# Starting each layer of a two-layer decoder trunk: loads, semaphores and engine assignment in the first phase

## The chip, the cores and the metric

The kernel runs on one core of one Trainium2 chip. The metric is the device time of one execution in microseconds; of the kernel before, three executions were timed, and one more was taken with the hardware profiler.

## The reference

512 tokens of width 1024 go through two layers. All arithmetic is float32.

```python
for l in range(DEPTH):                     # DEPTH = 2
    h = rmsnorm(x, attn_norm[l])
    proj = h @ w_in[l]                     # 1184 columns for heads and latents, 2048 for gates
    ya = sliding_window_attention(...) @ w_oa[l]   # 8 heads, 2 kv heads, window 128, sinks
    yb = causal_block_attention(...) @ w_ob[l]     # low-rank q and kv, rotary part of the key
    x = x + (sigmoid(ga) * ya + sigmoid(gb) * yb) @ w_o[l]
    x = x + hier_moe(rmsnorm(x, ffn_norm[l]), ...) # best of 4 groups, then best 2 of its 8 experts
```

## The kernel before

The program has one instruction stream for each engine, written by hand, and semaphores between them; an engine works through its stream in order, so a wait holds up all that stands behind it. Tokens are tiled in four tiles (`tt`) of 128 rows; the width of 1024 in eight chunks (`k`) of 128.

**The first phase of a layer.** For each tile, `square` (ScalarE) sums x squared, `x_rstd` (GpSimd) turns the sum into 1/rms, `x_norm` (ScalarE) scales the rows, `x_T` (TensorE, eight transposes, and VectorE, two multiplies by the norm's gain) makes `hT`, the normed rows transposed. The gain is a column vector: small loads bring it to `colrows`, TensorE transposes them (L806), VectorE copies them to `cols`. The projection is done in three passes of a rounded float32 format: h is split by `x_hi` (ScalarE) and `x_lo` (VectorE) in `hT_hi` and `hT_lo`, and the 512 columns of weight chunk 0 by `c0_hi` (ScalarE) and `chunk_lo` (GpSimd) in `c_hi` and `c_lo`. `project_hi` is 16 matmuls (hT_hi and hT_lo on c_hi, L830 and L831), `project_lo` is 8 (hT_hi on c_lo, L839). TensorE's order is x_T(0), x_T(1), project_hi(0), x_T(2), project_hi(1), x_T(3), project_lo(0), project_hi(2), project_lo(1), project_hi(3) and on. Chunk 1 (512 columns) follows in the same way, with GpSimd for its `c_lo`, then the 160 columns of chunk 2 (`project_narrow`), whose slot also holds w_qb and w_kvb. In layer 0 ScalarE does `c0_hi` after its four pairs of square and x_norm; in layer 1 ahead of them.

**The loads.** SP issues them in order. A ring of six slots of 16 KB a partition takes weights: chunk 0, 1 and 2 in slots 0, 1 and 2; then, each when its slot is free, g0, w_oa, g2, g1, g3 and w_ob, in this order, then w_o. The gate products run between the attention's units; their counter is `gates_ps`. ScalarE rounds w_oa and w_ob (L677) late in the attention.

**The experts.** 32 experts run one after the other on gathered rows (L1196, L1218); their weights, 3 MB each, stream through six buffers that share the ring's memory. GpSimd gathers rows and scatters results to `y_rows` in DRAM (L1740).

**The boundary.** After the last expert GpSimd waits for the scatters and for chunk 0 of the next layer, then clears nearly all semaphores and raises `moe_done`; every engine waits for it before it begins layer 1. SP then loads the results (`load_y`, L390, 1 MB for each tile) and VectorE adds them to x (`combine`, L1252 and L1254), one step for each of the two experts of a token. The same add ends the kernel.

```python
                    if l + 1 < L:
                        pool.wait_ge(c_ld[0], 16 * (l + 2))
                        pool.dma_reset(sem_range)
                        pool.sem_clear(sem_range)
                    pool.sem_inc(moe_done, 1)
```

## Time and profile before

| what | value |
|---|---|
| median of three executions | 1403.81 us (1402.01 to 1405.63) |
| the profiled execution | 1401.0 us, its span 1399.2 us |
| TensorE (PE) matmuls, busy | 1188.8 us, 85% of the span |
| VectorE (DVE), ScalarE (ACT), GpSimd (POOL), busy | 39%, 32%, 24% |
| DMA | 287.82 MB, mean 206 GB/s |
| TensorE's mean granted clock | 0.937 of full speed |

The span runs from the first to the last instruction. Busy shares are averages over stages with different limits: in the experts' stages the DMA engines move 400 to 412 GB/s and TensorE waits for weights; elsewhere TensorE is nearly always at work. Times in the rows are microseconds from the start of the span. PEld is TensorE's weight load, SPq, ACTq and POOLq are the queues of the engines that issue transfers. In brackets stands how long the engine was idle before the row, and what ended that.

### The profile page before, as it was taken

Reading aid. Unit: us, or ns where it says so; the run is one execution under the profiler, and the core shown is the slowest. Engines: PE = TensorE matmul, PEld = TensorE weight load, DVE = VectorE, ACT = ScalarE, POOL = GpSimd, SP = SyncE. Lnnn points to the kernel's source line nnn. Section 1 sums busy time; section 2 is a strip of 40 time slices with the busy share of each in tenths; the row PEclk is TensorE's granted clock in tenths of the full one; section 3 lists DMA queues with packets and bytes.
Section 4 is the critical chain, followed back from the end, with each engine's and each line's share of the span. In section 5 each row is a group of like instructions: output and inputs, shape, how many; then the busy total and the mean of one; then the engine's idle time right before and its main releaser. Section 6 shows DMA issues by size and latency. Waiting matters only on the chain. (4 is left out here: it accounts for less than half of the span.)

```text
span 1399.2 us, 15132 instructions
## 1 busy us (share of the span) xinstructions
PE 1188.8 (85%) x5332; PEld 676.2 (48%) x5332; DVE 549.4 (39%) x1139; ACT 453.3 (32%) x1085; POOL 339.2 (24%) x340
## 2 busy tenths in 40 slices
PE   3889999989995999888459899999899859998772
PEld 3664454457773444323147545445577734442220
DVE  2436773348523222111163467533493332221113
ACT  5214453352120333223152235433530213332220
POOL 3622000007401232221145220000372013232210
PEclk9999999999995999999869999999999769999996
DMA  7250310121447999999821221101306469999995
GB/s 255 71 96 11 140 46 16 60 92 49 180 158 278 391 408 410 411 411 412 320 108 61 61 90 61 61 1 61 121 20 270 184 264 409 410 411 412 410 394 203
DMA packets 89434, 287.82 MB, mean 206 GB/s; under 512 B 16365, under 2 KB 21572, under 8 KB 80128
## 3 DMA queue, kind: packets, MB, share of 16 engines
q1 hardware_dynamic: 74432, 263.35, 49.3%
q0 software_dynamic: 10240, 16.82, 3.3%
q10 hardware_dynamic: 4672, 6.53, 1.3%
q8 instruction: 47, 0.77, 0.2%
q14 instruction: 43, 0.35, 0.1%
HBM read 278.78 MB, written 24.64 MB: 217 GB/s over the span
## 5 line engine op out<-in xcount | busy, mean ns | idle before, releaser
L1196 PE MATMUL bank<-expert_gate_up,xeT 128*64 128x512 f32 x1024 | 244.7, 620 | 41.8 <-DMA expert_gate_up<-w_exp_up_dram 38.8
L942 PE MATMUL bank<-hT,ring 128*128 128x512 f32 x512 | 253.4, 603 | 2.5 <-ACT gate_tanh L584 1.6
L1643 DVE TENSOR_TENSOR gu<-bank,gu_half 64x512 f32<-64x512 f32 x64 | 43.7, 683 | 341.9 <-ACT gu_half L753 341.9
L1196 PEld LDWEIGHTS bank<-expert_gate_up,xeT 128*64 128x64 f32 x1024 | 82.0, 142 | 194.8 <-issue 132.6
L1740 POOL DMA_INDIRECT y_rows<-y_expert,idx_scatter x64 | 64.8, 1013 | 325.0 <-ACT y_expert L773 272.5
L1218 PE MATMUL bank<-expert_down,heT 128*64 128x512 f32 x512 | 124.0, 601 | 9.1 <-issue 2.1
L1721 POOL TENSOR_TENSOR w_oab_lo<-ring,w_oab_hi 128x512 fp32r<-128x512 f32 x32 | 46.1, 1460 | 303.1 <-ACT w_oab_hi L677 303.1
L753 ACT ACTIVATE gu_half<-bank 64x512 f32<-64x512 f32 x64 | 38.0, 593 | 240.6 <-PE bank L1196 240.6
L942 PEld LDWEIGHTS bank<-hT,ring 128*128 128x128 f32 x512 | 83.9, 191 | 64.2 <-issue 58.7
L1735 POOL DMA_INDIRECT gathered<-h_rows,idx_gather x64 | 65.9, 1029 | 77.3 <-DVE idx_scatter L1634 48.1
L1446 DVE TENSOR_REDUCE unit_stats<-bank 128x1 f32<-128x128 f32 (+3 forms) x64 | 31.4, 491 | 125.2 <-PE bank L1001 125.2
L648 ACT ACTIVATE probs<-bank,unit_stats 128x128 f32<-128x128 f32 (+3 forms) x64 | 33.8, 528 | 102.3 <-DVE unit_stats L1447 102.3
L773 ACT ACTIVATE y_expert<-bank 128x512 f32<-128x512 f32 x64 | 38.2, 597 | 76.0 <-PE bank L1218 76.0
L830 PE MATMUL bank<-c_hi,hT_hi 128*128 128x512 f32 x128 | 53.9, 421 | 9.4 <-ACT c_hi L500 7.6
L1218 PEld LDWEIGHTS bank<-expert_down,heT 128*64 128x64 f32 x512 | 36.6, 136 | 52.3 <-issue 52.3
L1079 PE MATMUL bank<-oabT_hi,w_oab_hi 128*128 128x512 f32 x128 | 51.9, 405 | 10.1 <-DVE oabT_lo L1472 5.1
L1079 PE MATMUL bank<-w_o_hi,mergedT 128*128 128x512 f32 x128 | 51.5, 402 | 3.3 <-DVE mergedT L1500 3.3
L831 PE MATMUL bank<-c_hi,hT_lo 128*128 128x512 f32 x128 | 52.4, 409 | 0.0
L1676 POOL TENSOR_TENSOR st<-st,minus_half 128x1 f32<-128x1 f32 (+3 forms) x40 | 50.8, 1270 | 3.3
L1081 PE MATMUL bank<-oabT_hi,w_oab_lo 128*128 128x512 f32 x128 | 51.3, 401 | 0.0
L1080 PE MATMUL bank<-oabT_lo,w_oab_hi 128*128 128x512 f32 x128 | 51.2, 400 | 0.0
L1684 POOL TENSOR_TENSOR c_lo<-ring,c_hi 128x512 fp32r<-128x512 f32 x32 | 44.4, 1410 | 28.0 <-ACT c_hi L500 13.9
(193 smaller groups left out, 1957.7 us busy)
## 6 DMA issues: line engine op xcount, KB each, us to landing
expert_gate_up<-w_exp_gate_dram SPq DMA_DIRECT2D x64, 1024.0 KB, 18.2
expert_gate_up<-w_exp_up_dram SPq DMA_DIRECT2D x64, 1024.0 KB, 22.2
expert_down<-w_exp_down_dram SPq DMA_DIRECT2D x64, 1024.0 KB, 21.8
ring<-w_in_dram SPq DMA_DIRECT2D x12, 2048.0 KB, 8.0
ring<-w_o_dram SPq DMA_DIRECT2D x4, 2048.0 KB, 11.0
y_loaded<-y_rows SPq DMA_DIRECT2D x8, 1024.0 KB, 8.9
ring<-w_oa_dram SPq DMA_DIRECT2D x4, 1024.0 KB, 12.2
ring<-w_ob_dram SPq DMA_DIRECT2D x2, 2048.0 KB, 8.0
```

What stands on the lines that cost most here:

```text
L830: pe.matmul(bank[i % 4][:, :], hT_hi[:, k, ts], c_hi[c][:, k, :], start=k == 0, stop=False)
L831: pe.matmul(bank[i % 4][:, :], hT_lo[:, k, ts], c_hi[c][:, k, :], start=False, stop=False)
L942: ins = pe.matmul(b[:, :], w[:, k, col:col + P], hT[:, k, :], start=k == 0, stop=k == KD - 1)
L1079: pe.matmul(out_, w_hi, x_hi, start=first, stop=False)
L1080: pe.matmul(out_, w_hi, x_lo, start=False, stop=False)
L1081: return pe.matmul(out_, w_lo, x_hi, start=False, stop=last)
L1196: ins = pe.matmul(bank[2 + e % 2][n * SLOTS:(n + 1) * SLOTS, :], xeT[:, e % 2, c, n * SLOTS:(n + 1) * SLOTS], w[:, n * 4 + c], start=c == ...
L1218: ins = pe.matmul(bank[6 + e % 2][n * SLOTS:(n + 1) * SLOTS, :], heT[:, e % 2, k, :], dn_w[s][:, k, n * 512:(n + 1) * 512], start=k == 0, ...
L1676: return pool.tensor_tensor(dst, dst, minus_half[:, 0:n], ALU.pow)
L1721: ins = pool.tensor_tensor(wab_lo[z][:, :, m * P:(m + 1) * P], wab_tile(z, m), wab_hi[:, m % 2, z, :, :].bitcast(F32), ALU.subtract)
L1735: pool.indirect_dma_start(gath[:, j, :], None, h_dram, bass.IndirectOffsetOnAxis(idx_g[:, e:e + 1], 0), bounds_check=2 * T - 1, oob_is_err ...
L1740: pool.indirect_dma_start(y_dram, bass.IndirectOffsetOnAxis(idx_s[:, e:e + 1], 0), ye[:, j, :], None, bounds_check=4 * T - 1, oob_is_err=F ...
```

## The change

The first phase of a layer is arranged anew in five ways.

- **Semaphores.** Those of the first phase are no longer among the cleared ones; their waits count on through the layers. GpSimd raises a new one, `scattered`, when the scatters are done, and SP waits for that alone before `load_y`. GpSimd clears the rest after the four rstds of layer 1, and the engines wait for `moe_done` at later places: TensorE after x_T(3), VectorE and ScalarE after their part of the first phase, SP after its loads.
- **Places.** Chunk 0 goes to slot 1, its low part over it, its high part to slot 2; chunk 1 to slot 0. Chunk 2 has a place of its own at 128 KB, `rope_tmp` goes to 48 KB. Towards layer 1, chunk 0 is loaded first, chunk 1 second, and chunk 2 after the y loads. The gates' loads change slots and order: g0, g2, g1, g3, w_ob, w_oa.
- **Queues at the start.** x comes first on SP's queue; the constants and the column rows go by ScalarE's queue; chunk 0 comes in two halves; the seven small broadcasts follow on SP's queue behind it, and for layer 1 ahead of its chunk 0.
- **Layer 0.** VectorE does `x_norm`. ScalarE does its four squares first, and `c0_hi` in two halves between the `x_hi`.
- **Layer 1.** VectorE, in place of GpSimd, makes the low part of chunk 0 (`c0_rest`), ahead of the combines; the second half of combine(2) goes behind `x_lo(0)`, combine(3) behind `x_lo(1)`.

TensorE's wait for `hT_hi` and `hT_lo` is now one for each half tile, the column rows go to bank 4.

```diff
-        c_hi = [at("c0_hi", [P, KD, 512], F32R, 128 * K), at("c1_hi", [P, KD, 512], F32R, 48 * K)]
-        c_lo = [at("c0_lo", [P, KD, 512], F32R, 0), at("c1_lo", [P, KD, 512], F32R, 16 * K)]
+        c_hi = [at("c0_hi", [P, KD, 512], F32R, 32 * K), at("c1_hi", [P, KD, 512], F32R, 48 * K)]
+        c_lo = [at("c0_lo", [P, KD, 512], F32R, 16 * K), at("c1_lo", [P, KD, 512], F32R, 0)]
+        CAT = [1, 0]
...
-                sp.dma_start(cst[:, :], consts).then_inc(cst_ld, 16)
                 for tt in range(TT):
                     sp.dma_start(X[:, tt, :], x[0, tt * P:(tt + 1) * P, :]).then_inc(yl[tt], 16)
-                load_rows(0)
                 load_c0(0)
+                load_small(0)
                 load_c1(0)
...
                     sp.wait_ge(pj, 2 * TT)
+                    load("g2", (k_view(0, 512), w_in_cols(l, C_GATE + 1024, 512)))
+                    sp.wait_ge(p2_rope, TT)
+                    load("g1", (k_view(3, 512), w_in_cols(l, C_GATE + 512, 512)))
+                    sp.wait_ge(gates_ps, 4)
+                    load("g3", (k_view(2, 512), w_in_cols(l, C_GATE + 1536, 512)))
+                    sp.wait_ge(gates_ps, 8)
+                    load("wob", (k_view(0, 1024, 0, 4), w_ob[l].rearrange("(k p) n -> p k n", p=P)))
+                    sp.wait_ge(gates_ps, 12)
                     oa = w_oa[l].rearrange("(g j d) n -> g d j n", g=2, j=4)
                     load("woa", *[(k_view(3, 1024, 0, 4)[g * AD:(g + 1) * AD], oa[g]) for g in range(2)])
...
                     if l + 1 < L:
                         load_rows(l + 1)
-                        sp.wait_ge(yp, EXP - 4 + CREDIT)
+                        load_small(l + 1)
+                        sp.wait_ge(gu, EXP - 4 + CREDIT)
+                        load_c0(l + 1)
+                        sp.wait_ge(gu, EXP - 1 + CREDIT)
                         load_c1(l + 1)
-                        sp.wait_ge(gu, EXP - 1 + CREDIT)
-                        load_c0(l + 1)
-                        load_c2(l + 1)
-
-                    sp.wait_ge(moe_done, l + 1)
+
+                    sp.wait_ge(scattered, l + 1)
                     for tt in range(TT):
                         load_y(tt)
+                    if l + 1 < L:
+                        load_c2(l + 1)
+                        sp.wait_ge(moe_done, l + 1)
+                        sp.sem_inc(entered, 1)
...
             def _(act):
+                act.dma_start(cst[:, :], consts).then_inc(cst_ld, 16)
+                for dst, src in col_rows(0):
+                    act.dma_start(dst, src).then_inc(rows_ld, 16)
                 for l in range(L):
...
+                    if l == 0:
+                        for tt in range(TT):
+                            square(tt)
+                        x_hi(0)
+                        for k in range(4):
+                            c0_hi(k)
+                        x_hi(1)
+                        for k in range(4, KD):
+                            c0_hi(k)
+                        x_hi(2)
+                        x_hi(3)
+                    else:
+                        for k in range(KD):
+                            c0_hi(k)
+                        square(0)
+                        x_norm(0)
+                        square(1)
+                        x_norm(1)
+                        x_hi(0)
+                        square(2)
+                        x_norm(2)
+                        x_hi(1)
+                        square(3)
+                        x_norm(3)
+                        x_hi(2)
+                        x_hi(3)
                         act.wait_ge(moe_done, l)
...
                     x_T(3)
+                    if l > 0:
+                        pe.wait_ge(moe_done, l)
+                        pe.sem_inc(entered, 1)
                     project_lo(0)
...
+                    def c0_rest(k):
+                        dve.wait_ge(c0_h, l * KD + k + 1)
+                        dve.tensor_tensor(c_lo[0][:, k, :], slot(CAT[0])[:, k * 512:(k + 1) * 512],
+                                          c_hi[0][:, k, :].bitcast(F32), ALU.subtract).then_inc(c0_l, 1)
+
+                    def x_norm(tt):
+                        dve.wait_ge(rs_x, tt + 1)
+                        dve.tensor_scalar(xn[:, tt, :], X[:, tt, :], stats[:, 4 + tt:5 + tt], None,
+                                          ALU.mult).then_inc(xn_ok, 1)
...
+                    if l == 0:
+                        x_norm(0)
+                        x_norm(1)
+                        x_T(0)
+                        x_norm(2)
+                        x_lo(0)
+                        x_norm(3)
+                    else:
+                        for k in range(KD):
+                            c0_rest(k)
+                        combine(0, l - 1)
+                        combine(1, l - 1)
+                        combine(2, l - 1, range(1))
+                        x_T(0)
+                        x_lo(0)
+                        combine(2, l - 1, range(1, 2))
+                    x_T(1)
+                    x_lo(1)
                     if l > 0:
...
+                        combine(3, l - 1)
                     x_T(2)
                     x_lo(2)
                     x_T(3)
...
                     else:
-                        for k in range(KD):
-                            chunk_lo(0, k)
-                            if k in (3, 5, 6, 7):
-                                x_rstd((3, 5, 6, 7).index(k))
+                        for tt in range(TT):
+                            x_rstd(tt)
+                        pool.dma_reset(sem_range)
+                        pool.sem_clear(sem_range)
+                        pool.sem_inc(moe_done, 1)
...
-                    if l + 1 < L:
-                        pool.wait_ge(c_ld[0], 16 * (l + 2))
-                        pool.dma_reset(sem_range)
-                        pool.sem_clear(sem_range)
-                    pool.sem_inc(moe_done, 1)
+                    pool.sem_inc(scattered, 1)
```

## Rows read from the trace of the kernel before

**Rows 1.** Timeline, start of layer 0: start us, duration us, engine, line, operation, count.

```profile
14.81 0.28 PE L806 MATMUL bank<-cst,colrows 27*128 27x27 f32 x1 [14.81 <-DMA gainA<-a_k_norm_dram]
...
25.58 4.26 ACT L500 ACTIVATE c_hi<-ring 128x512 fp32r<-128x512 f32 x8
26.27 10.90 POOL L1684 TENSOR_TENSOR c_lo<-ring,c_hi 128x512 fp32r<-128x512 f32 x8 [1.78 <-ACT c_hi L500]
...
26.34 0.77 PE L830 MATMUL bank<-c_hi,hT_hi 128*128 128x512 f32 x1 [7.64 <-ACT c_hi L500]
...
36.85 2.07 PE L839 MATMUL bank<-c_lo,hT_hi 128*128 128x512 f32 x8
```

**Rows 2.** Loads by line at the start: x, chunk 0, ScalarE's fifth (issued 3.47).

```profile
L394 SPq DMA_DIRECT2D x_rows<-x_dram x4: 417/540/1078, 1.2 to 3.2; - x4
...
DMA to landing us min/median/max: 6.8/8.2/8.9
...
L378 SPq DMA_DIRECT2D ring<-w_in_dram x1: 477/477/477, 6.6 to 6.6; - x1
...
DMA to landing us min/median/max: 13.5/13.5/13.5
...
DMA to landing us min/median/max: 8.8/8.8/8.8
```

**Rows 3.** Groups by line and form, 0 to 60 us: busy us, mean ns | idle.

```profile
L1278 DVE TENSOR_TENSOR hT<-bank,cols 128x512 f32<-128x512 f32 x8 | 5.2, 686 | 10.3 <-PE bank L814 10.3
...
L518 ACT ACTIVATE hT_hi<-hT 128x512 fp32r<-128x512 f32 x8 | 4.9, 628 | 9.0 <-DVE hT L1278 9.0
...
L512 ACT ACTIVATE xn<-x_rows,stats 128x1024 f32<-128x1024 f32 x4 | 4.6, 1147 | 3.9 <-POOL stats L1676 3.9
...
L507 ACT ACTIVATE xn<-x_rows 128x1024 f32<-128x1024 f32 x4 | 4.2, 1044 | 2.6 <-DMA x_rows<-x_dram 2.6
```

**Rows 4.** The same view of VectorE over the whole span.

```profile
L1462 DVE TENSOR_SCALAR probs<-probs,unit_stats 128x512 f32<-128x512 f32 x16 | 7.8, 487 | 0.6
```

**Rows 5.** Stretch 26 to 28: busy of PE, PEld, DVE, ACT, POOL; PEclk, DMA.

```profile
26.00:28.00 2.00, 1.66 (x4) 1.42 (x5) 0.00 (x0) 2.00 (x5) 1.73 (x2) 0.50 1.07 403
```

**Rows 6.** Timeline, boundary of the layers.

```profile
686.78 0.98 POOL L1740 DMA_INDIRECT y_rows<-y_expert,idx_scatter  x1 [2.03 <-issue]
...
696.38 2.08 SPq L390 DMA_DIRECT2D y_loaded<-y_rows  x4
...
702.88 1.83 DVE L1252 SCALAR_TENSOR_TENSOR x_rows<-y_loaded,weights,x_rows 128x1024 f32<-128x1024 f32 x1 [5.68 <-DMA y_loaded<-y_rows]
...
718.21 0.77 PE L830 MATMUL bank<-c_hi,hT_hi 128*128 128x512 f32 x1 [1.74 <-issue]
...
729.21 2.07 PE L839 MATMUL bank<-c_lo,hT_hi 128*128 128x512 f32 x8
```

**Rows 7.** Last three scatters and layer 1's chunk 0, by line, with landings.

```profile
L1740 POOL DMA_INDIRECT y_rows<-y_expert,idx_scatter x3: 982/982/982, 675.8 to 686.8; - x3
...
DMA to landing us min/median/max: 5.6/5.7/6.0
...
L378 SPq DMA_DIRECT2D ring<-w_in_dram x1: 6811/6811/6811, 671.3 to 671.3; - x1
DMA to landing us min/median/max: 21.3/21.3/21.3
```

**Rows 8.** Chain that ended last, end of the kernel: start, us, what.

```profile
1374.20 2.89 DMA y_rows<-y_expert,idx_scatter
1377.36 2.48 issue
```

**Rows 9.** Timeline, end of the kernel: the first combine.

```profile
1384.80 1.28 DVE L1252 SCALAR_TENSOR_TENSOR x_rows<-y_loaded,weights,x_rows 128x1024 f32<-128x1024 f32 x1 [15.38 <-DMA y_loaded<-y_rows]
```

**Rows 10.** Timeline, layer 0: w_ob issued, w_oa first read.

```profile
254.96 0.37 SPq L405 DMA_DIRECT2D ring<-w_ob_dram  x1
...
290.51 1.15 ACT L677 ACTIVATE w_oab_hi<-ring 128x512 fp32r<-128x512 f32 x2
```

202 lines of the change are left out of this document (85 added, 117 removed).

## The prediction

> **What bounds the kernel now.** I read the page first: TensorE (PE) is busy 85% of the span, and one core carries everything, so a gain must come from a stretch where PE idles and must reach the next stretch without being absorbed. Then I read the timeline at the two places that the diff rewrites, the starts of the two layers, with the waits that end last there; then the landings of the transfers; then the places where loads are reordered.
>
> Start of layer 0 [rows 1]: PE transposes the column rows at 14.81, released by the last small load of `rows_ld`, and starts the projection proper (L830) only at 26.34, released by ScalarE's `c_hi`. ScalarE gets to `c_hi` at 25.58 because in its program `c0_hi` stands behind all four pairs of square and `x_norm`. Chunk 0 had landed at 6.6 + 13.5 = 20.1 [rows 2], so its data is not the last thing. Each square waits for nothing but x, while each `x_norm` waits about 3.9/4 = 1.0 us for GpSimd's rstd and then takes 1.15 [rows 3]. The first chunk's first pass pair, the transposes and the second tile follow without a gap, and `project_lo(0)` runs from 36.85 to 38.9 [rows 1]. From there PE has a 24-matmul job per tile and I found no long wait; what comes earlier here comes earlier everywhere behind.
>
> Layer boundary [rows 6]: the last scatter is issued at 686.78 and lands 5.7 later, at 692.5; the new chunk 0 lands at 671.3 + 21.3 = 692.6 [rows 7]. SP issues the y loads at 696.38, VectorE adds the first at 702.88, PE starts L830 at 718.21 and `project_lo(0)` at 729.21, ending 731.3. At the kernel's end the same wait has no clearing of semaphores in it: scatter lands after 2.89 us, then 2.48 us of issue until the y loads [rows 8], and the first combine comes at 1384.80 [rows 9], 4.9 us after the first y load's issue at 1379.9 (the end of that 2.48 plus a few hundredths).
>
> **Part 1, layer 0.** x moves to the front of SP's queue (one issue of 0.4 us less), constants and column rows go to ScalarE's queue, the seven small broadcasts go behind chunk 0. x lands at 8.0, then every 1.35 us to 12.1 [rows 2]; I keep 8.0. On ScalarE's queue the last of five small loads, issued at 3.47, landed 8.8 later, at 12.3, beside x [rows 2]; now constants and four rows stand there. Rows at 10 is my value, 6.5 (no sharing) and 12.3 the bounds. VectorE waits for them before its first `x_norm`, so this matters: it is free at about 10.75, and rstd(0) is ready at 8.0 + 1.24 (a square and its accumulator read) + 1.0 = 10.2.
>
> The sharing of engines between queues: x and ScalarE's queue's loads landed in turns, 8.0, 9.3 and so on against 12.3 for the last [rows 2]. The Trainium skill, "DMA: Bandwidth & Descriptors", section "Queues, rings and completion order", says that an engine takes packets in turn from the queues that have work; by that rule the constants, now beside x, hold x(0) back as much as they did ahead of it and nothing is won by being first, by the issue alone 0.4 us would be. The sum takes nothing for it.
>
> `x_norm` on VectorE has no row in this form. The nearest: a TENSOR_SCALAR of 128x512 in SBUF is 0.49 [rows 4], so two of them, 0.97, is the upper bound and one, 0.49, the lower; I take 0.75. Then, with the durations 0.69 and 0.63 of [rows 3]: `x_norm` 0 and 1 end at 12.25; PE transposes tile 0 from 11.6 to 13.5; VectorE's two multiplies end 14.25; ScalarE, done with its fourth square at 13.3, copies hT_hi by 14.9, VectorE's rest comes by 16.3, the first half by 15.65. ScalarE's four `c0_hi` (4.26/8 = 0.53 each [rows 1]) run 14.9 to 17.1. PE starts L830 at about 15.7. The second half of c0 stands behind `x_hi(1)`, which waits for VectorE's `x_lo(0)`, `x_norm(3)` and `x_T(1)`: 18.95, so `c0_hi(7)` ends at 21.2 and the pair of passes at 22.0, against 31.5 (26.34 plus sixteen passes). GpSimd's `c_lo` (10.90/8 = 1.36 each) ends at 26.4, before PE wants it. Then transposes 1.2, `project_hi(1)` 3.7 to 4, transposes 1.0, `project_lo(0)` 2.07: 30.0 against 38.9, that is 8.9.
>
> PE's clock takes something back. Before, L830 began at granted clock 0.50 [rows 5], the 1.2 GHz level, at 0.43 us a matmul, and was at 0.26 or less by 36.85 (2.07 for eight) [rows 1]; it rose while PE ran without gaps. Now PE has gaps between halves of the first tile. If eight further matmuls run at 0.43 in place of 0.23 it is 1.6 us; I charge 0.4. Layer 0: 8.5. Bounds: if chunk 0's halves land no earlier than before, at 20.1, ScalarE's order puts `c0_hi(7)` at 25.7, the pair's end at 26.5, gain 5; rows at 12.3 alone costs 1.8; if `x_norm` is 0.49, clock costs nothing and rows come by 8, gain 10.5.
>
> **Part 2, layer 1.** The wait for c0 and the clearing leave the path. Release to y issue was 696.38 - 692.5 = 3.9; at the kernel's end the same step is 2.8 [rows 8], so clearing is worth 1.1. Transfers: c2 (1.9 MB) leaves the queue ahead of the last scatter and goes behind y. The scatter took 5.7 with that traffic and 2.9 without [rows 7, 8]; five more broadcasts go ahead of chunk 0, so some of chunk 1 is still in flight. I take 5.0: 0.7. First y took 6.5 (696.38 to 702.88), at the end 4.9: 1.6. Sum 3.4; the first combine at 699.5. Bounds 1.1 (both transfers as before) and 5.5 (both as at the end: 1.1 + 2.8 + 1.6).
>
> From the first combine on: before, 15.3 us to L830 and 28.4 to the end of `project_lo(0)` [rows 6]. A combine half was 1.83 with GpSimd's `c_lo` beside it and 1.28 without [rows 6, 9]; `c_lo` of chunk 0 is now on VectorE, eight of 0.69, between 686 and 692, under the wait for y (uncovered it would cost 5.5). After: two combines 5.15, one half 6.4; square(0) 2.65 to 3.9, `x_norm(0)` 4.75 to 5.9, square(1) and `x_norm(1)` end 9.0, `x_hi(0)` 10.1, `x_lo(0)` first half 10.25, but PE stands in order behind the transposes of tile 1 (9.1 to 11.1): L830 at +11.1, 4.2 sooner. Then ScalarE and VectorE set the end: combine(2)'s second half 12.2, `x_norm(2)` 15.45, `x_hi(1)` 16.55, `x_lo(1)` 17.35, combine(3) 19.95, square(3), rstd and `x_norm(3)` 23.2, transposes 24.2, `project_lo(0)` ends +26.1. PE idles 1.8 in between; of 4.2 only 2.3 is left. GpSimd clears after rstd(3), +22.0 plus 1.1 = 23.1, before PE asks at 24.2; late by 1.5 would cost just that. The step from the first combine: 2.3, bounds 0.6 and 4.2. Layer 1: 5.7, bounds 1.7 and 9.7.
>
> The rule on the pair of engines: combine at 1.83 against 1.28 is a loss of 0.55 a half beside GpSimd [rows 6, 9]. The Trainium skill, "SBUF — State Buffer", section "Terms", has VectorE and GpSimd exclude each other for a whole instruction; by it a half would have grown by up to one `c_lo`, 1.36, and moving the work would give up to 0.8 more a half. The trace shows less, and the sum goes by the trace.
>
> **Part 3, the reordered loads.** g2 goes earlier. w_oa now takes the place of w_ob, issued at 254.96, against its first reader at 290.51 [rows 10]: 35.6 us for a load; the slowest 2 MB load above took 21.3 [rows 7]. w_ob and g3 go one step earlier. rope_tmp only moves. Cost 0, hidden behind attention; uncovered, w_oa would cost what exceeds 35.6. The kernel's last phase loses one wait and one chain step: 0.
>
> **Sum.** 8.5 + 5.7 = 14.2. The profiled execution took 1401.0 (span 1399.2, 1.8 outside), so 1386.8; the median of the runs shown, 1403.8, is 2.8 above it, so 1389.6: I say 1390.
>
> **Rivals.** (a) Only layer 0 gives: y lands late behind chunk 1 and the chain by tile 3 absorbs the rest; layer 1 gives 1.7, the sum 10.2, time 1394. For: five more broadcasts ahead of c0 and c1; against: c2 leaves. Chance 0.2. (b) Layer 0 waits for rows or chunk 0: 5 and 5.7, time 1393; for: the row at 14.81, against: their new queue. 0.12. (c) Both at their upper bounds, 20.2: 1384. 0.1. (d) The earlier start is given back to a wait nearby, such as the preparation of chunk 1: below 4 us, time 1401. Against: chunk 1's copies follow PE's own jobs. 0.05. (e) Slower: PE's stop-and-go start leaves it at clock 0.50 through chunk 0 of both layers: 48 matmuls more at 0.43 than at 0.23 is 9.6 a layer, 19.2 in all against 14.2, time 1409. It decides from 36 matmuls a layer. For: gaps of 1 to 2 us; against: [rows 5] began at 0.50 and by 36.85 was fast. 0.03. The forecast has 0.5.
>
> **Numbers.** A measurement of this kernel tells about 0.3%, 4.2 us, from no change. Faster: 0.5 + 0.2 + 0.12 + 0.1 = 0.92; within: 0.05; slower 0.03. The range 1384 to 1397 takes in (a), (b), (c) and the sum of the lower bounds, 6.7, with nearly 0.9 of the chance.
>
> **What would show it.** L830 first at 15 to 17 us, `project_lo(0)` ending near 30; y loads at 691 to 695 less the 8.5 gained ahead; from first combine to L830 11 us; PE waiting for tile 3's transposes 1 to 2 us; no wait of ScalarE for w_oa. Wrong if a chunk lands after ScalarE asks, or if PE's clock rows at 22 to 35 us stay at 0.50.

## The result, and the profile after

The changed kernel took 1383.56 us, median of 4 executions (1381.7 to 1387.0), against 1403.24 for the kernel before (4, 1402.0 to 1405.6): ratio 0.9862, 95% interval 0.9845 to 0.9879. It is faster, by more than forecast: 1390 was said, with 1384 as the low end. Three further measurements of the same file gave 1388.23, 1384.22 and 1384.67; the 16 executions together have a median of 1385.1 and reach from 1381.7 to 1390.3, the 48 of the kernel before taken beside all runs a median of 1402.4, from 1399.8 to 1405.6. So the change is worth 17.3 us, where the forecast's sum was 14.2.

The profiled execution took 1381.7, span 1379.9. From its page, the span and the busy time of the engines:

```profile
span 1379.9 us, 15144 instructions
PE 1179.5 (85%) x5332; PEld 669.4 (49%) x5332; DVE 555.3 (40%) x1151; ACT 449.1 (33%) x1081; POOL 331.8 (24%) x332
```

Start of layer 0 in the timeline, against [rows 1, 3]. Chunk 0's two `c_hi` groups are ScalarE's, the `xn` row of VectorE is `x_norm`:

```profile
7.75 0.27 PE L826 MATMUL bank<-cst,colrows 27*128 27x27 f32 x1 [7.75 <-DMA colrows<-kv_a_norm_dram]
...
5.76 1.06 ACT L534 ACTIVATE xn<-x_rows 128x1024 f32<-128x1024 f32 x1 [1.12 <-DMA x_rows<-x_dram]
...
8.36 0.75 DVE L1304 TENSOR_SCALAR xn<-x_rows,stats 128x1024 f32<-128x1024 f32 x1
...
12.56 2.19 ACT L527 ACTIVATE c_hi<-ring 128x512 fp32r<-128x512 f32 x4
16.07 1.23 ACT L545 ACTIVATE hT_hi<-hT 128x512 fp32r<-128x512 f32 x2 [1.32 <-DVE hT L1310]
17.20 2.18 ACT L527 ACTIVATE c_hi<-ring 128x512 fp32r<-128x512 f32 x4
...
13.33 0.60 PE L850 MATMUL bank<-c_hi,hT_hi 128*128 128x512 f32 x1 [0.49 <-ACT c_hi L527]
...
17.96 0.47 PE L850 MATMUL bank<-c_hi,hT_hi 128*128 128x512 f32 x1 [2.41 <-ACT c_hi L527]
...
25.34 2.07 PE L859 MATMUL bank<-c_lo,hT_hi 128*128 128x512 f32 x8
```

The column rows are there at 7.75 instead of 14.81, x's first square starts at 5.76, the first pass (now L850) at 13.33 instead of 26.34, and `project_lo(0)` (now L859) at 25.34 instead of 36.85: 11.5 us. The pair of passes is cut by 2.41 us in which TensorE waits for the second four `c_hi`, which stand behind `x_hi(1)` (16.07). Why x is early is seen in the slices of 2 us (busy time of the five engines, granted clock, DMA share, GB/s), first the kernel before, then the changed one:

```profile
2.00:4.00 2.00, 0.00 (x0) 0.00 (x0) 0.00 (x0) 0.00 (x0) 0.00 (x0) 1.00 0.70 158
4.00:6.00 2.00, 0.00 (x0) 0.00 (x0) 0.01 (x1) 1.28 (x1) 0.00 (x0) 1.00 0.65 210
```

```profile
2.00:4.00 2.00, 0.00 (x0) 0.00 (x0) 0.00 (x0) 0.65 (x1) 0.00 (x0) 1.00 0.98 284
4.00:6.00 2.00, 0.00 (x0) 0.00 (x0) 0.06 (x1) 0.88 (x2) 0.00 (x0) 1.00 1.01 396
```

With five broadcasts on ScalarE's queue beside x, and the rows and gains issued behind it, the engines moved 158 and 210 GB/s; with the constants and the four column rows on ScalarE's queue instead, 284 and 396. Of the 2.2 us by which x is earlier, 0.45 are its earlier issue (0.73 instead of 1.18), the rest is the transfer (5.0 us instead of 6.8 from issue to landing). The boundary of the layers and the end of the kernel, against [rows 6, 8, 9]:

```profile
673.68 0.98 POOL L1784 DMA_INDIRECT y_rows<-y_expert,idx_scatter  x1 [2.03 <-issue]
...
682.23 2.11 SPq L410 DMA_DIRECT2D y_loaded<-y_rows  x4
...
687.13 6.34 DVE L1279 SCALAR_TENSOR_TENSOR x_rows<-y_loaded,weights,x_rows 128x1024 f32<-128x1024 f32 x5 [4.22 <-DMA y_loaded<-y_rows]
...
698.69 0.77 PE L850 MATMUL bank<-c_hi,hT_hi 128*128 128x512 f32 x1
...
711.87 1.40 PE L859 MATMUL bank<-c_lo,hT_hi 128*128 128x512 f32 x5
...
1354.54 3.27 DMA y_rows<-y_expert,idx_scatter
1358.08 2.50 issue
```

The release of the y loads is 8.55 us behind the last scatter's issue instead of 9.60, the first combine 4.90 behind that instead of 6.50, `project_lo(0)` 24.74 behind that instead of 26.33. At the kernel's end little changed: 3.27 and 2.50 us, against 2.89 and 2.48 in [rows 8]. Against [rows 10], w_oa is issued at 244.77 and first read at 289.78, 45 us later: Part 3's zero holds.

The gain by stretches, read from the starts of these rows (lo is `project_lo(0)`), in all four profiles of the changed kernel, each against the one profile of the kernel before; again, again2 and again3 are the three further measurements:

| stretch | forecast | first profile | again | again2 | again3 |
|---|---|---|---|---|---|
| start to lo, layer 0 | 8.5 | 11.5 | 9.8 | 11.6 | 11.7 |
| lo to the last scatter's issue | 0 | 1.6 | -1.6 | 0.2 | 0.2 |
| to the y loads' issue | 1.8 | 1.05 | 0.2 | 0.9 | 0.9 |
| to the first combine | 1.6 | 1.6 | 1.5 | 1.7 | 1.6 |
| to lo, layer 1 | 2.3 | 1.6 | 1.6 | 1.6 | 1.6 |
| to the end of the span | 0 | 2.0 | -0.7 | 2.9 | -0.3 |
| sum | 14.2 | 19.3 | 10.9 | 18.9 | 15.8 |

The first row misses its forecast in all four. The last, where the forecast had nothing, is 2.0 and 2.9 in two of them and slightly negative in the other two, so one profile alone does not tell what the change is worth there. What the 2.0 and 2.9 come from shows 14.2 us behind `project_lo(0)` of layer 1. Kernel before, then changed: GpSimd's low part of chunk 1, VectorE's two multiplies of the second `qn` and TensorE's `project_T(1)` waiting for it:

```profile
743.38 2.95 POOL L1684 TENSOR_TENSOR c_lo<-ring,c_hi 128x512 fp32r<-128x512 f32 x2 [0.83 <-ACT c_hi L564]
...
742.59 0.69 DVE L1325 TENSOR_TENSOR qn<-bank,st 128x512 f32<-128x512 f32 x1 [3.47 <-POOL st L1676]
743.42 1.77 DVE L1332 TENSOR_TENSOR qn<-qn,gainA 128x512 f32<-128x512 f32 x1
...
745.25 0.66 PE L863 MATMUL bank<-cst,qn 128*128 128x128 f32 x4 [2.61 <-DVE qn L1332]
```

```profile
726.08 3.06 POOL L1727 TENSOR_TENSOR c_lo<-ring,c_hi 128x512 fp32r<-128x512 f32 x2 [0.91 <-ACT c_hi L587]
...
725.21 0.69 DVE L1370 TENSOR_TENSOR qn<-bank,st 128x512 f32<-128x512 f32 x1 [2.60 <-POOL st L1719]
726.05 0.69 DVE L1377 TENSOR_TENSOR qn<-qn,gainA 128x512 f32<-128x512 f32 x1
...
726.79 0.66 PE L883 MATMUL bank<-cst,qn 128*128 128x128 f32 x4 [1.46 <-DVE qn L1377]
```

The second multiply takes 1.77 us where it starts 0.04 behind GpSimd's `c_lo`, and 0.69 where it starts 0.03 ahead. TensorE waits 2.61 or 1.46, and behind the longer wait its clock falls to the lower level (1.2 GHz), slices of 2 us again, before and changed, both just behind that wait:

```profile
746.00:748.00 2.00, 2.00 (x7) 1.59 (x6) 0.00 (x0) 0.00 (x0) 1.83 (x3) 0.55 0.00 0
748.00:750.00 2.00, 2.00 (x7) 1.59 (x6) 1.48 (x3) 1.00 (x2) 0.63 (x2) 0.60 0.00 0
```

```profile
728.00:730.00 2.00, 2.00 (x10) 1.67 (x9) 0.00 (x0) 0.67 (x2) 1.83 (x3) 1.00 0.02 4
730.00:732.00 2.00, 2.00 (x10) 1.65 (x9) 0.69 (x1) 0.96 (x2) 2.00 (x2) 1.00 0.73 169
```

0.45 and 0.40 of two slices of 2 us, all busy, are 1.7 us, and the wait is 1.15 longer: 2.85, the 2.9 of again2. The order of the two instructions goes with the program and not with the execution. Of the 20 profiles of this study, the six of kernels with the old order of the combines and GpSimd making chunk 0's `c_lo` all have `c_lo` first, by 0.03 to 0.05 us, and 1.77 to 1.80 us for the multiply; the other 14 have the multiply first, by 0.03 to 0.21, and 0.69 or 0.70.

The fall of the clock is less firm. Four profiles have the wait of 2.61 us in layer 1, and in one of them, late_prest, no fall follows. The changed kernel, in turn, has a pause of its own, ahead of `x_T(3)`, 0.8 us before `project_lo(0)` of layer 1. In the first profile and again2 the clock stays up behind it, in again and again3 it falls. The pause and the slices behind it, first profile, then again:

```profile
711.03 1.09 PE L834 MATMUL bank<-cst,xn 128*128 128x128 f32 x8 [1.82 <-ACT xn L539]
...
712.00:714.00 2.00, 2.00 (x11) 1.65 (x10) 2.00 (x4) 0.56 (x2) 0.00 (x0) 1.00 0.04 8
```

```profile
716.80 1.09 PE L834 MATMUL bank<-cst,xn 128*128 128x128 f32 x8 [2.36 <-ACT xn L539]
...
718.00:720.00 2.00, 2.00 (x6) 1.57 (x5) 1.90 (x4) 0.78 (x2) 0.00 (x0) 0.50 0.00 0
```

From `project_lo(0)` of layer 1 to its first gate matmul it takes 69.95 us in the kernel before, 67.3 in the first profile and again2, and 69.6 in again and again3: with the fall behind `x_T(3)`'s pause nearly all of the gain is gone.

### The profile page after: what moved, and what is told of

Same layout as the page of the kernel before. It is cut to its first block and busy times, and to the rows that moved or that the text cites. A ratio compares the mean times of both kernels' runs of the same rounds, so it can differ in the third digit from the quotient of the medians.

```text
span 1379.9 us, 15144 instructions
## 1 busy us (share of the span) xinstructions
PE 1179.5 (85%) x5332; PEld 669.4 (49%) x5332; DVE 555.3 (40%) x1151; ACT 449.1 (33%) x1081; POOL 331.8 (24%) x332
## 5 line engine op out<-in xcount | busy, mean ns | idle before, releaser
L1219 PE MATMUL bank<-expert_gate_up,xeT 128*64 128x512 f32 x1024 | 240.7, 612 | 46.5 <-DMA expert_gate_up<-w_exp_up_dram 43.5
L850 PE MATMUL bank<-c_hi,hT_hi 128*128 128x512 f32 x128 | 52.6, 411 | 2.9 <-ACT c_hi L527 2.9
L1207 PE MATMUL bank<-cst,gathered 128*128 128x128 f32 x256 | 42.6, 290 | 10.0 <-DMA gathered<-h_rows,idx_gather 10.0
## 6 DMA issues: line engine op xcount, KB each, us to landing
ring<-w_o_dram SPq DMA_DIRECT2D x4, 2048.0 KB, 10.9
```

The costliest lines, as they stand in the source:

```text
L850: pe.matmul(bank[i % 4][:, :], hT_hi[:, k, ts], c_hi[c][:, k, :], start=k == 0, stop=False)
L1207: ins = pe.transpose(bank[e % 2][:, c * P:(c + 1) * P], g[:, c, :], ident)
L1219: ins = pe.matmul(bank[2 + e % 2][n * SLOTS:(n + 1) * SLOTS, :], xeT[:, e % 2, c, n * SLOTS:(n + 1) * SLOTS], w[:, n * 4 + c], start=c == ...
```

## Experiments

**Layer 0, part by part.** order0 has the new loads and the old order of work:

```diff
-                        for tt in range(TT):
-                            square(tt)
+                        square(0)
+                        x_norm(0)
+                        square(1)
+                        x_norm(1)
                         x_hi(0)
-                        for k in range(4):
-                            c0_hi(k)
+                        square(2)
+                        x_norm(2)
                         x_hi(1)
-                        for k in range(4, KD):
+                        square(3)
+                        x_norm(3)
+                        for k in range(KD):
                             c0_hi(k)
                         x_hi(2)
...
-                        x_norm(0)
-                        x_norm(1)
                         x_T(0)
-                        x_norm(2)
                         x_lo(0)
-                        x_norm(3)
```

> Layer 0's order of work as before (ScalarE scales the rows and rounds chunk 0 last), its loads as changed. Theory A (order and loads each hold a share): x at 5.7, four pairs of square and x_norm on ScalarE take to 21.3, L830-like first pass at 22 and project_lo(0) ends at 34 to 35, that is 7 us later than the changed kernel; time 7 us longer. Theory B (the loads gave all): project_lo(0) ends within 2 us of 27.4.

loads is the reverse, the old loads with the new order of work:

```diff
+                sp.dma_start(cst[:, :], consts).then_inc(cst_ld, 16)
                 for tt in range(TT):
                     sp.dma_start(X[:, tt, :], x[0, tt * P:(tt + 1) * P, :]).then_inc(yl[tt], 16)
+                load_rows(0)
+                sp.dma_start(gainA[:, 0, :], a_q_norm[0].unsqueeze(0).broadcast_to([P, AD])).then_inc(small_ld, 16)
+                sp.dma_start(gainA[:, 1, :], a_k_norm[0].unsqueeze(0).broadcast_to([P, AD])).then_inc(small_ld, 16)
                 load_c0(0)
-                load_small(0)
                 load_c1(0)
...
-                act.dma_start(cst[:, :], consts).then_inc(cst_ld, 16)
-                for dst, src in col_rows(0):
-                    act.dma_start(dst, src).then_inc(rows_ld, 16)
+                for dst, src in (
+                    (gainB[:, 0, :], b_q_norm[0].unsqueeze(0).broadcast_to([P, QK])),
...
+                    act.dma_start(dst, src).then_inc(small_ld, 16)
```

> All loads of the start are issued as the kernel before issued them (constants, x, rows and two gains on SyncE's queue, five broadcasts on ScalarE's), the compute order stays the changed one. Order0 kept the new loads with the old compute order and had the first project_lo(0) at 32.9 us, against 25.3 to 27.0 changed and 36.9 before. Theory A (most of the eleven to twelve us of layer 0 come from x and the column rows landing earlier, at 5.8 and 7.8 instead of 8.0 and 14.8, as VectorE's first x_norm stands behind the rows): the rows land near 14.8 again, project_lo(0) starts at 32 to 33.5, the whole is 5.5 to 7 us slower than the changed kernel (near 1392 against 1386.6). Rival B (the compute order alone does it, rows are needed only later): project_lo(0) starts at 28 to 29, 2 us slower.

order0 took 1391.86 (0.993, interval 0.9913 to 0.9947), loads 1389.75 (0.991, 0.9893 to 0.9926). `project_lo(0)` started at 32.87 and at 29.17. The timeline of loads (its L858 is L850):

```profile
12.46 0.27 PE L834 MATMUL bank<-cst,colrows 27*128 27x27 f32 x1 [12.46 <-DMA colrows<-kv_a_norm_dram]
...
18.66 0.47 PE L858 MATMUL bank<-c_hi,hT_hi 128*128 128x512 f32 x1 [1.22 <-ACT c_hi L535]
21.79 0.47 PE L858 MATMUL bank<-c_hi,hT_hi 128*128 128x512 f32 x1 [0.92 <-ACT c_hi L535]
```

Of the 11.55 us (36.85 less 25.30) the order of work gives 7.7 (36.85 less 29.17) or 7.6 (32.87 less 25.30), the loads 4.0 or 3.9: they add up. Part of these sums is TensorE's clock: of the 16 matmuls of the first pass pair seven ran at 0.43 us in the kernel before, thirteen in order0, none in loads and one in the first profile, at 0.2 us more for each. For loads I had said 32 to 33.5 from rows near 14.8; they came at 12.46, and the rival's place was nearer. The reason lies in a part of the change that loads does not undo. TensorE's wait for the rows counted six loads before, the two `gainA` loads last, and [rows 1] names one of these as what released it; in the changed kernel, and so in loads, it counts the four rows:

```diff
-                    pe.wait_ge(rows_ld, 96 * (l + 1))
+                    pe.wait_ge(rows_ld, 64 * (l + 1))
```

So the 7.7 holds this shorter wait beside the order of work, and the 4.0 leaves it out; it was not run alone. x's first square started at 7.94 with the old loads, at 7.70 to 8.02 in the kernel before, and at 5.55 to 6.14 with the new.

cst_first moves only the constants back ahead of x on SyncE's queue:

```diff
+                sp.dma_start(cst[:, :], consts).then_inc(cst_ld, 16)
                 for tt in range(TT):
                     sp.dma_start(X[:, tt, :], x[0, tt * P:(tt + 1) * P, :]).then_inc(yl[tt], 16)
...
-                act.dma_start(cst[:, :], consts).then_inc(cst_ld, 16)
```

> Constants ahead of x on SP's queue as before; column rows stay on ScalarE's queue and no broadcast stands beside x. x landed at 8.0 before and at 5.7 after. Theory A: it was the small broadcasts of ScalarE's queue that held x up; then x lands at 6.2 to 6.8 here (0.4 us of issue and 0.4 MB more), and the span is 0.5 to 1 us longer than the changed one. Theory B: being first is what counts; then x lands at 7.5 to 8 and the span is 2 us longer.

1383.50 (0.9869, 0.9852 to 0.9885), the first square at 5.30, earlier than either theory had it, `project_lo(0)` at 24.25. In best, with the same order, the square starts at 6.39. Having x first is worth nothing that these runs show, as the forecast had it. cst_first has constants ahead of x and the four rows beside it, and moved 331 GB/s from 2 to 4 us; so what made x earlier is that the five broadcasts are gone from ScalarE's queue, or that the rows and gains no longer follow x on SyncE's. loads moved both together, so which of them is not told apart.

early makes all of layer 0's `c_hi` ahead of `x_hi(1)`:

```diff
                         x_hi(0)
-                        for k in range(4):
+                        for k in range(KD):
                             c0_hi(k)
                         x_hi(1)
-                        for k in range(4, KD):
-                            c0_hi(k)
```

> In layer 0 ScalarE makes all eight c_hi before x_hi(1), instead of four before and four behind it. Theory A (the second half of the first pass pair waits for c_hi, 0.8 to 2.4 us at 16 to 18 us, and a pause of 2 us there is what takes TensorE's clock to 0.50 behind it): the pause is under 1 us, no stretch at 0.50 between 16 and 24 us, project_lo(0) starts at 23.5 to 25 instead of 25.3 to 27.0. Rival B (the pause only moves: x_hi(1) is now late for project_hi(1)): TensorE waits 1.5 to 2.5 us ahead of the second tile, project_lo(0) starts at 25 to 27.

1380.86 (0.9837, 0.982 to 0.9853), 4.2 us below the 1385.1. The pause is gone and the clock does not fall there (of the four profiles of the changed kernel it had fallen there in again alone), 0.80 us of waiting is left ahead of the second tile, `project_lo(0)` starts at 24.30.

**The same kernel again,** three times.

> The changed kernel, unchanged, once more. The gain of 19.3 us in the span was 11.5 up to the end of the first project_lo(0), 4.3 from the last scatter to the same point of layer 1, and 3.5 in stretches whose instructions did not change, where drops of the granted clock to 0.50 after short pauses of PE are missing (one near 400 us in layer 0, one near 745 in layer 1). Theory A: whether such a pause meets a drop is chance from one execution to the next; then this profile has drops at other places, and the two changed stretches are the same within 0.5 us while the others move by 1 to 3 us. Theory B: they are a fixed result of the new timing; then the same drops stand at the same places and the span is 1379.9 within 1 us.

> The changed kernel once more, unchanged, on this chip, as the measure for the three beside it. Theory A (the time of this kernel moves with TensorE's clock: 1383.6 and 1388.2 so far, with 33.9 and 39.1 us of TensorE time lost to a granted clock below 1.00): this run is between 1383 and 1389, and the lost time follows it, above 38 where the run is above 1387, below 35 where it is below 1384. Rival B (the 4.6 us between the two executions lay elsewhere, in transfers): the lost time does not follow the run's time.

> The changed kernel, unchanged, for the third time. Medians so far 1383.6, 1388.2 and 1384.2, all twelve executions together 1386.6. Theory A: 1383 to 1388. It shows whether the first result, 1383.6, lay low.

again took 1388.23 (0.9901, 0.9884 to 0.9917), again2 1384.22 (0.9882, 0.9855 to 0.9909), again3 1384.67 (0.9871, 0.9849 to 0.9894). again and again2 ran on one chip, so the chip is not the cause. again starts `project_lo(0)` at 27.02, again2 at 25.30, with the same work ahead. In again the first half of the pass pair ran at the upper level from its fourth matmul on, so the pause for `c_hi` was 1.99 us, and the clock fell behind it; in again2 the first half ran at 0.43 us a matmul, the pause was 0.79, and it did not fall. Slices of 2 us of again:

```profile
16.00:18.00 2.00, 0.18 (x1) 0.00 (x0) 1.90 (x3) 1.72 (x4) 2.00 (x3) 1.00 0.18 46
18.00:20.00 2.00, 1.83 (x5) 1.48 (x6) 2.00 (x2) 1.59 (x4) 2.00 (x3) 0.56 0.24 82
20.00:22.00 2.00, 2.00 (x9) 1.50 (x8) 0.26 (x1) 0.00 (x0) 2.00 (x2) 0.58 0.82 297
```

The sum of lost TensorE time (its busy time at the lower level, halved), by which theory A was to be judged, does not follow the run's time: 39.1 us at a span of 1388.3 and 38.7 at 1380.3, so theory A fell in this form. It counts stretches among the experts where TensorE is not what sets the pace. By stages it does follow: from lo of layer 0 to 92 us again falls 1.2 further behind again2, with 1.3 us more of lost TensorE time between 60 and 150; from lo of layer 1 to 778 us 2.3 further, with 2.5 more between 690 and 850, which is the fall behind `x_T(3)`'s pause. The same pause before w_oab (2.55 us, released by VectorE) had a fall of the clock behind it in again and none in the first profile:

```profile
304.00:306.00 2.00, 2.00 (x8) 1.53 (x7) 1.37 (x3) 1.12 (x4) 0.00 (x0) 0.74 1.05 390
306.00:308.00 2.00, 2.00 (x6) 1.61 (x5) 0.00 (x0) 0.57 (x2) 1.87 (x2) 0.50 1.05 385
```

```profile
302.00:304.00 2.00, 1.89 (x8) 1.61 (x9) 1.88 (x4) 1.28 (x4) 0.00 (x0) 1.00 1.04 382
304.00:306.00 2.00, 2.00 (x10) 1.64 (x9) 0.00 (x0) 0.93 (x2) 1.52 (x2) 1.00 1.05 386
```

**Pauses filled.** fill puts unread transposes into two pauses of layer 0 and three of layer 1; fill2 is the same file, before_fill the kernel before with the same lines:

```diff
+                    pe.wait_ge(te, NU)
+                    for _ in range(16):
+                        pe.transpose(bank[3][:, 0:P], ident, ident)
                     for m in range(KD):
                         if m == 0:
-                            pe.wait_ge(te, NU)
...
+                    for _ in range(12):
+                        pe.transpose(bank[6][:, 0:P], ident, ident)
                     h2_T(0)
...
+                    if l > 0:
+                        for _ in range(14):
+                            pe.transpose(bank[3][:, 0:P], ident, ident)
                     x_T(3)
```

> Three pauses of TensorE in each layer are filled with transposes whose results nobody reads: 16 behind the last values of attention (a pause of 2.55 us), 12 ahead of the h2 transposes (1.98), 14 ahead of the transposes of tile 3 at the layer's start (2.36 in layer one). Theory A (the granted clock falls behind such a pause, and it is the pause that does it): the stretches at 0.50 near 304, 389, 717, 988 and 1076 are gone, 7 to 8 us less than the changed kernel beside it. Rival B (the clock falls when it falls, for a reason outside this kernel's pauses): the stretches stay, within 1 us of the changed kernel, or 0.5 slower for transposes that delay the work behind them.

> fill once more, beside before_fill. It took 1379.6, and should take 1378 to 1381 again, within 4 us over its executions where the changed kernel's range over 5 to 9: a clock that does not fall behind pauses leaves less to vary. Rival B: its executions spread as the changed kernel's do.

> The kernel before, with three pauses of TensorE a layer filled with unread transposes, as in fill. Theory A (the steps at the two layer starts are the change's own, 11.5 or 9.8 and 4.3 us, 14 to 16 in sum, and the 2 to 5 us behind them are TensorE's clock): it takes 1394 to 1397, 5 to 8 less than the kernel before, and fill2 lies 14.5 to 16.5 below it. Rival B (the change gains 18 to 20 by itself, in stretches behind too): the distance to fill2 is 18 or more.

fill took 1379.64 (0.9837, 0.9815 to 0.986) beside again2's 1384.22, fill2 1376.47 (0.9821, 0.9799 to 0.9842) beside again3's 1384.67: 4.6 and 8.2 us less, where 7 to 8 was said. The four executions of fill2 lie within 2.2 us, but those of again3 beside it within 2.4, so that filling makes the time steadier is not shown. TensorE's clock stays at the upper level (2.4 GHz) in all five places. fill2, just behind the filled pause:

```profile
302.00:304.00 2.00, 2.00 (x11) 1.65 (x10) 0.48 (x1) 1.15 (x2) 0.77 (x1) 1.00 1.04 384
```

before_fill took 1398.38 (0.9968, 0.9958 to 0.9978), 3.8 less than the kernel before, where 5 to 8 was said. Its losses there are gone too, but it lies 21.9 above fill2 and 18.7 above fill, where theory A had 14.5 to 16.5. That theory fell: with equal pauses filled, the change gives more than the steps at the layer starts. 13.0 of the 25.0 between the profiles of before_fill and fill2 are there at lo of layer 0, and 2.5 come between lo of layer 1 and 746 us. This led to the rows on the second `qn` above.

**That wait taken away.** before_swap and after_swap have the same one edit, in the kernel before and in the changed one:

```diff
                     project_lo(2)
-                    project_T(1)
                     project_lo(3)
+                    project_T(1)
```

> The kernel before with one edit: project_lo(3) stands ahead of project_T(1) in TensorE's program, so that the wait for VectorE's second qn has a pass of 2 us in front of it. Before, that wait is 2.61 us in both layers and the granted clock falls behind it in both (1.6 and 1.5 us of TensorE time lost). In best the wait left over was 0.82 with no fall. Theory A (the wait and the fall of the clock cost their own time): 1.8 + 1.6 + 1.8 + 1.5 = 6.7 us less than the kernel before, 1395 to 1397. Rival B (the chain through GpSimd's rstd sets the pace and the time goes to the next project_T): 0 to 2 us less.

> The changed kernel with the same edit. Layer 0's wait of 2.61 is there too, layer one's is 1.46 with no fall of the clock behind it. Theory A: 1.8 + 1.5 + 0.6 = 3.9 us less than the changed kernel (1384.7 on the last chip, 1386 over all executions), and the distance to before_swap is 2.8 us smaller than between the kernels without the edit (16 to 17.5), so 13 to 15. Rival B: the distance stays at 16 to 18.

before_swap took 1395.90 (0.9957, 0.9945 to 0.9969), 6.5 less than the kernel before, where 6.7 was said; after_swap 1382.60 (0.9857, 0.9842 to 0.9873), 2.5 less than the 1385.1, where 3.9 was said. The distance shrinks from 17.3 to 13.3, by 4.0, where theory A had 2.8 and rival B nothing; with four executions of a kernel that ranges over 8.6 us, this is uncertain by about 3 either way. In before_swap VectorE's multiply is still long, and TensorE's wait is 0.82:

```profile
743.32 1.80 DVE L1332 TENSOR_TENSOR qn<-qn,gainA 128x512 f32<-128x512 f32 x1
...
745.18 0.66 PE L863 MATMUL bank<-cst,qn 128*128 128x128 f32 x4 [0.82 <-DVE qn L1332]
```

So the wait and the clock behind it cost their own time in the kernel before. That they are the whole gain behind lo of layer 1 is not shown: after_swap's profile has the fall behind `x_T(3)`'s pause, and from lo of layer 1 to the first gate matmul it takes 69.5 us, before_swap 67.1. And late_prest, below, has the wait of 2.61 us back, with no fall of the clock behind it, and is no slower than the changed kernel, 1385.26 against 1385.1.

**Layer 1, part by part.** l1_undone has GpSimd's `c_lo` and the old order of the combines again, and GpSimd clears ahead of raising `scattered`, once chunk 1 has landed; late_c0 loads chunk 1 first and chunk 0 behind it; late_prest is late_c0 with GpSimd's `c_lo` and the old combines too. Of these cuts, the combines are those of l1_undone and late_prest, the loads those of late_c0 and late_prest, the clearing, last, that of l1_undone alone:

```diff
-                        for k in range(KD):
-                            c0_rest(k)
                         combine(0, l - 1)
...
-                        combine(2, l - 1, range(1))
                         x_T(0)
+                        combine(2, l - 1)
                         x_lo(0)
...
-                        sp.wait_ge(gu, EXP - 4 + CREDIT)
-                        load_c0(l + 1)
                         sp.wait_ge(gu, EXP - 1 + CREDIT)
                         load_c1(l + 1)
+                        load_c0(l + 1)
...
+                    if l + 1 < L:
+                        pool.wait_ge(c_ld[2], 16 * (l + 2))
+                        pool.dma_reset(sem_range)
+                        pool.sem_clear(sem_range)
+                        pool.sem_inc(moe_done, 1)
                     pool.sem_inc(scattered, 1)
```

> Layer 1's start as before: GpSimd waits for chunk 1's load and clears the semaphores before the y loads, makes the low part of chunk 0 beside the combines, and the combines stand in their old order; c2 stays behind y. Theory A: from the last scatter's landing to the end of layer 1's project_lo(0) 38.8 us before, 34.8 after; here 37 to 38, time 2.5 to 3.5 us longer. Theory B (the y transfer gave it): 35.5 at most.

> Layer one's chunks are loaded as the kernel before did it: chunk 1 first, and chunk 0 only after the wait for the last expert. Theory A (that chunk 0 is split and free early is what shortened the stretch between the first combine and the first projection; undoing the new order of the combines alone cost nothing): chunk 0 lands near 692, VectorE's eight c_lo (5.5 us) and ScalarE's c_hi then stand ahead of or beside the first combine, which comes 3 to 5 us later, and the whole is 3 to 5 us slower. Rival B (the y loads set the start either way): the first combine moves by less than 1 us and the time stays within 1 us.

> Layer one's first chunk loaded last, as before, and its c_lo on GpSimd, as before, with the combines in the old order; only the clearing stays where the change put it. Either of the two undone alone cost nothing between the first combine and project_lo(0) (24.7 and 24.15 us against 24.7 changed, 26.3 before). Theory A (the 1.6 to 2.2 us come from GpSimd's eight c_lo no longer running beside VectorE's combines, which either an early chunk 0 or VectorE's doing them ahead of y gives): that stretch is 26 to 26.5 us, a combine half 1.8 us instead of 1.28, and the whole 1.5 to 2 us slower than late_c0. Rival B (the stretch was longer before for TensorE's clock there alone): it is 24 to 24.8.

They took 1386.52 (0.9888, 0.9872 to 0.9905), 1385.83 (0.9882, 0.9858 to 0.9907) and 1385.26 (0.9872, 0.9853 to 0.989), in this order; the theory A of each had it 1.5 to 5 us slower. From the first combine to lo it is 24.15, 24.74 and 25.10 us, against 24.74 changed and 26.33 before. None of these parts carries the 1.6. ScalarE's `c_hi` and GpSimd's `c_lo` in the kernel before, then in late_prest:

```profile
699.19 4.27 ACT L500 ACTIVATE c_hi<-ring 128x512 fp32r<-128x512 f32 x8 [13.45 <-issue]
...
699.91 5.92 POOL L1684 TENSOR_TENSOR c_lo<-ring,c_hi 128x512 fp32r<-128x512 f32 x4 [12.15 <-ACT c_hi L500]
```

```profile
683.67 2.19 ACT L526 ACTIVATE c_hi<-ring 128x512 fp32r<-128x512 f32 x4 [0.55 <-DMA ring<-w_in_dram]
...
686.71 4.92 POOL L1734 TENSOR_TENSOR c_lo<-ring,c_hi 128x512 fp32r<-128x512 f32 x4 [8.90 <-ACT c_hi L526]
```

Before, GpSimd begins it at 699.91, next to the combines from 702.88 on; in late_prest, with chunk 0 loaded last and GpSimd doing it, four of the eight are done 0.3 us behind the start of the first combine at 691.35. What let them go earlier is that ScalarE's `c_hi` no longer stands behind the clearing of the semaphores, nor behind the five broadcasts that ScalarE issued from 696.46 to 699.15 in the kernel before. That follows from the program and the rows; a kernel that undoes this alone was not run. l1_undone's early clearing cost 1.4 to 2.2 us between last scatter and y loads (10.74 against 8.55 to 9.37), where the forecast had 1.1.

c1_after_y loads chunk 1 of layer 1 behind the y loads:

```diff
-                        sp.wait_ge(gu, EXP - 1 + CREDIT)
-                        load_c1(l + 1)
...
                     if l + 1 < L:
+                        load_c1(l + 1)
                         load_c2(l + 1)
```

> Layer one's chunk 1 (2 MB) is loaded behind the y loads instead of beside the last scatters. Theory A (the tail of chunk 1 shares the DMA engines with the last scatter, as the forecast's term of 0.7 and its bound of 2.8 had it): from the last scatter's issue to the y loads' issue 6.7 to 7 us instead of 9.3, 2 to 2.6 us less in all. Rival B (the scatter takes 5.5 us by itself): that stretch stays at 9.0 to 9.4 and the time is the same; c2, now behind chunk 1, is asked for late enough either way.

1383.64 (0.9876, 0.9855 to 0.9896) beside again2's 1384.22.

```profile
676.52 0.98 POOL L1783 DMA_INDIRECT y_rows<-y_expert,idx_scatter  x1 [2.03 <-issue]
...
681.77 1.92 SPq L410 DMA_DIRECT2D y_loaded<-y_rows  x4
```

The release is 5.25 us behind the scatter instead of 8.74 (5.99 in best and 6.53 in best2, which have the same edit): the traffic beside the last scatter costs 2.2 to 3.5, where the forecast had 2.8 as its upper bound. The whole gained 0.6, within the noise: in its profile 1.5 us went ahead of the boundary.

**Together.** best has cst_first, early, fill, c1_after_y, the swap, two more filled pauses (8 transposes each ahead of the last two `project_T`), and GpSimd's `c_lo` with the old combines; best2 leaves out the first and the last.

> Together: the constants ahead of x on SyncE's queue, all c_hi of layer 0 early, c_lo of layer one on GpSimd again and the combines in the old order, chunk 1 of layer one behind y, project_lo(3) ahead of project_T(1) in both layers, and six pauses of TensorE a layer filled with unread transposes. Added up from the runs of each: 7 for the pauses filled against 1386.6, 1 to 2 for c_hi, 2 to 3 for chunk 1, 0.6 for the combines, 2 for project_T(1) in layer 0: 1372 to 1376. Rival B (each of these gives its time back to the same waits behind): 1379 as with the pauses alone.

> best without two of its parts: the constants go on ScalarE's queue again and c_lo of layer one and the combines are as changed. In best x's first square began at 6.39 us, against 5.6 to 5.9 with the constants on ScalarE's queue, and from the first combine to project_lo(0) it took 25.2 us against 24.7. Theory A (both parts cost by themselves): 0.5 to 1.5 us less than best's 1370.5, 1369 to 1370. Rival B (their cost or gain is hidden): 1370 to 1371.

best took 1370.46 (0.976, 0.9743 to 0.9776), best2 1369.13 (0.976, 0.9738 to 0.9783): 33 us below the kernel before and 16 below the changed one; 1372 to 1376 was said of best. The 1.3 us between the two are within the noise. Between its first matmuls (the first three of the pass pair run at 0.43 us) and 400 us best2 has no stretch of TensorE at the lower level.

## Why the forecast was wrong, step by step

- **What bounds the kernel, and that a gain at a layer's start stays.** Right in the main: 9.8 to 11.7 us at lo of layer 0 were 8.3 to 13.1 at the last scatter, with the clock taking or giving 1.6 between.
- **Part 1, layer 0: 8.5, measured 11.5 (9.8 in again).** This is the failed step: the term was sized too small, and the first of it is "x lands at 8.0 [...]; I keep 8.0". x came at 5.8 and the rows at 7.75, not 10, so that L850 started at 13.33 instead of 15.7 and the second `c_hi` group ended at 19.4 instead of 21.2. That is 1.8 of the missing 3.0; 0.75 more lies between the pair's end and lo, 5.2 us instead of 5.95, and 0.4 is the clock's charge. The loads are worth 3.9 to 4.0. The 158 GB/s in the slice from 2 to 4 us could have been read in the trace of before. `x_norm` on VectorE took 0.75, as said. The bound of 10.5 kept x at 8.0 too, and so was passed. The order of ScalarE was right, its second `c_hi` group the wait that was said. The clock cost nothing up to lo in three of the four profiles and 1.7 in again.
- **The turns between queues.** The rule of the Trainium skill, "DMA: Bandwidth & Descriptors", section "Queues, rings and completion order", held for the question put to it: the order of constants and x is worth nothing (cst_first). It was no ground for keeping 8.0, since the change took loads away from beside x, too.
- **Part 2, up to the first combine: 3.4, measured 2.65 (first profile: 1.05 and 1.6), 1.7 to 2.6 in the others.** The y term held; clearing and scatter traffic came to 0.2 to 1.05 instead of 1.8, as chunk 1 stays beside the scatter, which by c1_after_y, best and best2 costs 2.2 to 3.5.
- **From the first combine to lo: 2.3, measured 1.6.** L850 came 11.56 behind the first combine instead of 11.1, and TensorE idled 1.8 to 2.4 us ahead of `x_T(3)`, where 1.8 was said; that its clock could fall behind this pause had no term. The combines did get rid of `c_lo` beside them (five in 6.34 us, 1.27 each, from 1.83), but that VectorE does it was not the reason: with GpSimd doing it the stretch is as short (24.15) or 0.35 longer (25.10).
- **"I found no long wait; what comes earlier here comes earlier everywhere behind": 0, measured 2.0, 2.9, -0.7 and -0.3 behind lo of layer 1.** This step failed in its reading: there was a wait of 2.61 us before `project_T(1)` in both layers of the kernel before. In layer 1 the change shortened it by 1.15 to 1.3 and the fall of the clock behind it did not come. In two of four profiles a fall behind the new pause ahead of `x_T(3)` took this back. As a size it is 1.0 us on the mean of the four, against 2.7 that layer 0 gave beyond its 8.5.
- **The range.** Its low end stood on rival (c), both upper bounds; layer 0 alone went over its bound, 11.5 against 10.5, while layer 1 gave 3.3 to 4.2 of its 9.7 up to lo: that the 1384 of rival (c) is near the result is luck. The first four executions lay 0.4 below that end, the median of all 16, 1385.1, 1.1 above it, 4.9 from the 1390 said. Of these 4.9, 1.4 are no step of the forecast: its 1403.8 for the kernel before came from three executions, and all 48 have 1402.4. Rivals (a), (b), (d) and (e) did not come.

What stays open: the 1.6 us gained between lo of layer 0 and the last scatter in the first profile, the 0.2 in again2 and the 1.6 lost in again are told only by the granted clock's rows. How much of the 17.3 us lies behind lo of layer 1 is open too. Why the clock falls behind the same pause in one execution and not in the next was not found.

## What to carry to other kernels

Read how fast the engines move the first bytes and what shares them, before keeping a landing time from the old trace. Where a reorder shifts two engines against each other by hundredths of a microsecond, look for pairs of VectorE and GpSimd instructions that start together behind it: who comes first can decide a microsecond. A pause of TensorE of 2 us can cost as much again in its clock: fill it or put other work into it. And before a gain of 2 us is put down to one stretch, read the same stretch in several profiles of the same kernel: here it was 2.9 in one and -0.7 in another.

## What the runs showed of the hardware

- VectorE's multiply of two operands in SBUF, 0.69 us alone, took 1.77 when it started 0.04 us behind GpSimd's `c_lo`; the `c_lo` pair took 3.06 when it started 0.03 behind the multiply, 2.53 alone. The Trainium skill, "SBUF — State Buffer", section "SBUF: two separate sides", has whichever of the two starts first hold their shared ports for the whole instruction while the other waits. By it the multiply would end at 743.38 + 1.26 (half of 2.53) + 0.69 = 745.33; it ended at 745.19, so here the trace agrees within 0.15.
- TensorE's clock fell to the lower level behind pauses of 1.9 to 2.6 us in some executions and not in others: at the 2.61 us before `project_T(1)` of layer 0 in 15 of 16 profiles, at the same wait of layer 1 in three of four, behind the 1.8 to 2.4 us ahead of `x_T(3)` in four of eleven. It stayed up where transposes filled the pauses (five places, in fill and in fill2). The Trainium skill, "TensorE: Matmul & The Clock Gate", section "What's actually happening", says that the number of slow matmuls at a kernel's start varies from run to run. The trace agrees: of the first seven matmuls of the pass pair, one, three, seven and seven went at the slow rate of 0.43 us in the four profiles of the changed kernel. A fall in the middle of the kernel varies here too.
- With five broadcasts on ScalarE's queue beside x, and rows and gains behind it, the 16 DMA engines moved 158 GB/s from 2 to 4 us (161 in loads), with constants and four rows in their place 274 to 285 (four profiles).
